# Expert order of a mixture-of-experts stage: from fixed by number to ranked on the chip by size

## The diff under test

Each expert gets a rank by its number of units. Experts 0, 1 and 2 stay in front. Of the other 29, places 3, 6, ... 27 take the nine largest, the ninth largest first and the largest last, and the two places behind each take the next smaller ones in falling order; the two smallest come last. The ranking is worked out in the routing part, with twelve more VectorE operations and two more trips through TensorE in the chain between the count and the places of the tokens. The expert at each place is written beside the control words, and SyncE reads it into a register for the address of each weight load from place 3 on. In the mixer GpSimd's four clears are issued before the last stores of states and of z in place of behind them.

```diff
--- before.py
+++ after.py
@@ -612,6 +612,12 @@
                 z_out(5)
                 gp.wait_ge(vector_once, ACST_READY)
                 gp.dma_start(acs_d.rearrange("c (h l) -> (c h) l", h=HEADS), acsT).then_inc(acs_stored, 16)
+                gp.wait_ge(mod_stored, 128)
+                gp.memset(xbl[:, 0:3], 0.0).then_inc(gpsimd_once, 1)
+                gp.wait_ge(wl_ready[0], 10)
+                gp.memset(S[0], 0.0).then_inc(gpsimd_once, 1)
+                gp.memset(BDa, 0.0).then_inc(gpsimd_once, 1)
+                gp.memset(BDx, 0.0).then_inc(gpsimd_once, 1)
                 sn_out(5)
                 sn_out(6)
                 z_out(6)
@@ -620,12 +626,6 @@
                 for b in range(2):
                     gp.wait_ge(xo_stored[b], 16 * 8)
                 gp.dma_start(zS, z_d[:, :, SEQ:TU].rearrange("k p t -> p k t")).then_inc(zS_loaded, 16)
-                gp.wait_ge(mod_stored, 128)
-                gp.memset(xbl[:, 0:3], 0.0).then_inc(gpsimd_once, 1)
-                gp.wait_ge(wl_ready[0], 10)
-                gp.memset(S[0], 0.0).then_inc(gpsimd_once, 1)
-                gp.memset(BDa, 0.0).then_inc(gpsimd_once, 1)
-                gp.memset(BDx, 0.0).then_inc(gpsimd_once, 1)
                 step(gp.tensor_tensor(xdS, xS[:, :, CONV - 1:4 * DEC:CONV],
                                       Dch[:, :].unsqueeze(2).to_broadcast([P, KT, DEC]), ALU.mult))
                 step(gp.tensor_tensor(yr, yr, xdS, ALU.add))
@@ -1450,6 +1450,8 @@
         rowidx = sb("rowidx", [P, P])
         slot_step = sb("slot_step", [P, NE])
         down_step = sb("down_step", [P, NE])
+        fixed = sb("fixed", [P, NE])
+        rank_at = sb("rank_at", [P, NE])
         lane = sb("lane", [P, 2])
         lane_int = sb("lane_int", [P, 2], I32)
         unit_of = sb("unit_of", [P, 4])
@@ -1481,6 +1483,7 @@
         gtmp = [at2(R0 + 2048 + NE * NTT * i, NTT, NE) for i in range(7)]
         gon = at(10240, 4 * NTT, EG, base=arena2).rearrange("p (a t) e -> p a t e", a=4)
         cnt = at2(10528, 6, NE)
+        key, picked, here_units, here, columns, starts = [at2(11264 + NE * i, NE, parts=NE) for i in range(6)]
         inrow = at2(0, 2 * NTT, P)
         intok = at2(R0, 2 * NTT, NBLK)
         inblk = at2(7168, 2 * NTT, NBLK)
@@ -1495,7 +1498,7 @@
         xT = at2(6784, 2, P)
         xg = [at2(9040 + DQ * b, DQ) for b in range(2)]
         idxT, idxS = [at2(9552 + NBLK * i, NBLK).bitcast(I32) for i in range(2)]
-        ctl = at2(9552 + 2 * NBLK, 4 * NBLK + 2 * NE + 1).bitcast(I32)
+        ctl = at2(9552 + 2 * NBLK, 4 * NBLK + 3 * NE + 1).bitcast(I32)
 
         def at5(off, *dims, parts=P):
             return at(off, *dims, parts=parts, base=ring)
@@ -1589,19 +1592,22 @@
         vc = sem("vector_step")
 
         tensor_once = sem("tensor_once")
-        (RANK_MM, TOKT_MM, CTL_MM, TOKS_MM) = \
-            (1, 2, 3, 4)
+        (RANK_MM, UNITS_MM, START_MM, TOKT_MM, CTL_MM, TOKS_MM) = \
+            (1, 2, 3, 4, 5, 6)
         vector_once = sem("vector_once")
-        (RSEL_READY, A_READY, RANK_READY, APART_READY, UNIT_READY, IDX_READY, CTL_READY, IDXS_READY) = \
-            (2, 4, 5, 6, 7, 8, 9, 10)
+        (RSEL_READY, A_READY, RANK_READY, HERE_READY, START_READY, APART_READY, UNIT_READY, IDX_READY, CTL_READY,
+         IDXS_READY) = (2, 4, 5, 6, 7, 8, 9, 10, 11, 12)
         scalar_once = sem("scalar_once")
         (REXP_READY,) = \
             (2,)
         gpsimd_once = sem("gpsimd_once")
-        ROWIDX_MADE, XG_ZEROED, AM_READY, PLACES_READY = 1, 2, 4, 5
+        ROWIDX_MADE, PLAN_MADE, XG_ZEROED, AM_READY, PLACES_READY = 1, 2, 3, 5, 6
         CTL_E = 4 * NBLK
         CTL_G = CTL_E + NE
         CTL_N = CTL_G + NE
+        CTL_O = CTL_N + 1
+        FIRST, EVERY = 3, 3
+        NBIG = (NE - FIRST) // EVERY
 
         SSD, LRU = 1, 0
         ORDER = [0, 1, 2, 3, NT, 4, 5, 6, 7]
@@ -1666,16 +1672,22 @@
                     if q + 1 >= 2:
                         load_x(q + 1)
 
-                def load_gate_up(x):
+                def expert_at(x):
+                    if x < FIRST:
+                        return x
+                    return sp.value_load(ctl[0:1, CTL_O + x:CTL_O + x + 1], min_val=0, max_val=NE - 1)
+
+                def load_gate_up(x, e):
                     s, w = ((x - 1) % 3, GU_AT[(x - 1) % 3]) if x else (3, 0)
                     for i, src in enumerate((w_gate, w_up)):
                         sp.dma_start(ring[:, w + 4096 * i:w + 4096 * i + 4096].rearrange("p (q f) -> p q f", q=QW),
-                                     src[0, x].rearrange("(q p c) f -> p q (c f)", q=QW, p=P)).then_inc(gu_loaded[s], 16)
-
-                def load_down(x):
+                                     src[0, bass.ds(e, 1)].rearrange("a (q p c) f -> p (a q) (c f)", q=QW, p=P))\
+                            .then_inc(gu_loaded[s], 16)
+
+                def load_down(x, e):
                     s, w = ((x - 1) % 2, DN_AT[(x - 1) % 2]) if x else (2, GU)
                     sp.dma_start(ring[:, w:w + DN].rearrange("p (c n) -> p c n", c=FF // P),
-                                 w_down[0, x].rearrange("(c p) n -> p c n", p=P)).then_inc(dn_loaded[s], 16)
+                                 w_down[0, bass.ds(e, 1)].rearrange("a (c p) n -> p (a c) n", p=P)).then_inc(dn_loaded[s], 16)
 
                 def copied_down(x):
                     return sp.value_load(ctl[0:1, CTL_E + x - 1:CTL_E + x], min_val=2, max_val=NBLK)
@@ -1684,18 +1696,19 @@
                     return sp.value_load(ctl[0:1, CTL_G + x - 1:CTL_G + x], min_val=2 * QW, max_val=QW * NBLK)
 
                 sp.wait_ge(pa_mm, NTT)
-                load_gate_up(0)
+                load_gate_up(0, expert_at(0))
                 sp.wait_ge(pb_mm, NTT)
-                load_down(0)
+                load_down(0, expert_at(0))
                 for x in (1, 2):
-                    load_gate_up(x)
-                    load_down(x)
+                    load_gate_up(x, expert_at(x))
+                    load_down(x, expert_at(x))
                 for x in range(NE):
                     sp.wait_ge(gu_loaded[(x - 1) % 3 if x else 3], 32 * ((x + 2) // 3 if x else 1))
                     sp.sem_inc(gu_here, 1)
                     if x >= 2 and x + 1 < NE:
+                        e = expert_at(x + 1)
                         sp.wait_ge(down_copied, copied_down(x - 1))
-                        load_down(x + 1)
+                        load_down(x + 1, e)
                     sp.wait_ge(dn_loaded[(x - 1) % 2 if x else 2], 16 * ((x + 1) // 2 if x else 1))
                     sp.sem_inc(dn_here, 1)
                     if x == 0:
@@ -1703,14 +1716,15 @@
                         sp.wait_ge(tensor_once, TOKS_MM)
                         for b, n in ((0, 5), (1, 4)):
                             sp.wait_ge(xp1_stored[b], 16 * n)
-                        load_gate_up(3)
+                        load_gate_up(3, expert_at(3))
                         for t in range(2):
                             sp.dma_start(xf[t], xp1_d[t * P:(t + 1) * P, :]).then_inc(xf_loaded[t], 16)
                     if x >= 1 and x + 3 < NE:
+                        e = expert_at(x + 3)
                         chunks = copied_gate_up(x)
                         sp.wait_ge(gate_copied, chunks)
                         sp.wait_ge(up_copied, chunks)
-                        load_gate_up(x + 3)
+                        load_gate_up(x + 3, e)
                     if x == NE - 3:
                         chunks = copied_gate_up(x)
                         sp.wait_ge(gate_copied, chunks)
@@ -1761,6 +1775,18 @@
                 for e in range(2):
                     step(gp.memset(down_step[:, e::2], float(DN_AT[e % 2] - DN_AT[(e + 1) % 2])))
                 gp.tensor_copy(lane[:, 0:1], lane_int[:, 0:1]).then_inc(gpsimd_once, 1)
+                big_at = rowint[:, 0:NBIG]
+                small_at = rowint[:, 32:32 + (EVERY - 1) * NBIG].rearrange("p (i j) -> p i j", i=NBIG)
+                middle = rank_at[:, FIRST:FIRST + EVERY * NBIG].rearrange("p (i j) -> p i j", i=NBIG)
+                step(gp.iota(big_at, pattern=[[-1, NBIG]], base=FIRST + NBIG - 1, channel_multiplier=0))
+                step(gp.iota(small_at, pattern=[[EVERY - 1, NBIG], [1, EVERY - 1]], base=FIRST + NBIG, channel_multiplier=0))
+                step(gp.tensor_copy(rank_at[:, :], eidx[:, :]))
+                step(gp.tensor_copy(middle[:, :, 0], big_at))
+                step(gp.tensor_copy(middle[:, :, 1:EVERY], small_at))
+                step(gp.tensor_scalar(fixed[:, :], eidx[:, :], -1.0, float(NE - 1), ALU.mult, ALU.add))
+                for e in range(FIRST - 1):
+                    step(gp.memset(fixed[:, e:e + 1], 2.0 ** 17 * (FIRST - e)))
+                gp.memset(fixed[:, FIRST - 1:FIRST], 2.0 ** 17).then_inc(gpsimd_once, 1)
 
                 gp.memset(ySs, 0.0).then_inc(ysd_zeroed, 1)
                 gp.memset(ysD4, 0.0).then_inc(ysd_zeroed, 1)
@@ -2123,6 +2149,12 @@
```

(31 more changed lines are left out.)

## The computation

```python
lg = vf @ w_rg + b_rg                       # 4 groups
g_sel = jnp.argmax(lg, axis=-1)
le = (vf @ w_re + b_re).reshape(T, 4, 8)    # 32 experts
le_sel = jnp.take_along_axis(le, g_sel[:, None, None], axis=1)[:, 0]
top_v, top_i = lax.top_k(le_sel, 2)
gate = pg[g_sel] * jax.nn.softmax(top_v, axis=-1)
eid = (g_sel[:, None] * 8 + top_i).reshape(-1)
...
def expert_block(args):
    xb, e = args
    hb = jax.nn.silu(xb @ w_gate[e]) * (xb @ w_up[e])
    return hb @ w_down[e]
...
ys = ypad[dest] * gw_s[:, None]
return jnp.zeros((T, D), v.dtype).at[tok_s].add(ys)
```

## Baseline

| what | value |
| --- | --- |
| time, median of 3 runs | 1575.79 us (1575.51 to 1576.97) |
| profiled execution: its time / span | 1590.03 us / 1588.3 us |
| PE busy | 1383.2 us (87%) |
| VectorE busy | 945.4 us (60%) |
| ScalarE busy | 571.9 us (36%) |
| granted TensorE clock, mean | 0.943 |
| unit matmuls, L2156 / L2174 | 5248 / 2624, that is 82 units of 64 and 32 |
| expert weights, three tensors | 32 loads of 2048.0 KB each |

### Its profile

How to read it: one execution, slowest core, us unless ns; L and a number is a source line. 1 busy time by engine, 2 the same in 40 slices (tenths; PEclk the granted TensorE clock), 3 DMA queues, 4 the chain that set the end, 5 groups by cost and what they waited for, 6 DMA issues and landing times.

```text
span 1588.3 us, 37042 instructions
## 1 busy us (share of the span) xinstructions
PE 1383.2 (87%) x13481; PEld 1028.0 (65%) x13481; DVE 945.4 (60%) x1688; ACT 571.9 (36%) x886; POOL 301.2 (19%) x316
## 2 busy tenths in 40 slices
PE   5799999989999997899997389999989999986664
PEld 4688989979888886686786355555545555553331
DVE  6755645768989898876776643423352423443439
ACT  4322223435566656531231032413341413342323
POOL 4000002210000001000000133343333333332310
PEclk8899999999999998999998599999999999998787
DMA  9666306543334435632236798985999768989953
GB/s 288 202 233 236 121 27 199 178 149 108 122 108 142 143 114 207 224 120 69 83 120 245 285 355 340 366 319 192 401 402 392 305 236 331 382 345 407 367 198 154
DMA packets 169582, 365.83 MB, mean 230 GB/s; under 512 B 16040, under 2 KB 94944, under 8 KB 166312
## 3 DMA queue, kind: packets, MB, share of 16 engines
q1 hardware_dynamic: 150616, 308.72, 53.2%
q0 software_dynamic: 18320, 54.08, 9.7%
q10 hardware_dynamic: 576, 2.10, 0.4%
HBM read 324.06 MB, written 45.63 MB: 233 GB/s over the span
## 4 chain that ended last, share of the span: by engine, by line
PE 39%; DVE 7%; issue 5%; DMA 3%; ACT 3%; DVEq 2%; SPq 2%; ACTq 0%; POOLq 0%
PE PS L2156 16%; PE PS L2031 10%; PE PS L2174 6%; DMA ring<-in_w_down_dram 3%; ACT ring L1966 2%; PE PS L2165 2%; PE PS L2144 1%; DVE big L2226 1%; PE PS L2062 1%; PE PS L2097 1%; SPq L1672 1%; DVE ring L2567 1%; DVEq L2491 1%; DVE ring L2572 1%; PE PS L2054 1%
## 5 line engine op out<-in xcount | busy, mean ns | idle before, releaser
L939 PE MATMUL PS<-big 128*128 128x344 f32 x2592 | 426.4, 325 | 1.7 <-DVE big L1192 1.7
L939 PEld LDWEIGHTS PS<-big 128*128 128x128 f32 x2592 | 415.4, 191 | 10.4 <-issue 6.7
L2156 PE MATMUL PS<-ring,arena 128*32 128x256 f32 x5248 | 324.9, 393 | 14.5 <-DVE arena L2472 12.4
L2156 PEld LDWEIGHTS PS<-ring,arena 128*32 128x32 f32 x5248 | 182.8, 113 | 132.6 <-issue 46.2
L1966 ACT ACTIVATE ring<-ring 128x1024 f32 x124 | 121.3, 1046 | 136.9 <-SPq L1695 82.7
L1807 POOL DMA_INDIRECT arena<-v_d,icur x84 | 97.0, 1154 | 336.5 <-DVE icur L2484 248.2
L2174 PE MATMUL PS<-ring,arena 128*32 128x256 f32 x2624 | 159.0, 382 | 1.0 <-DVE arena L2480 1.0
L2501 DVE COPY ring<-ring 128x1024 f32 x124 | 78.1, 690 | 97.1 <-SPq L1695 40.9
L1815 POOL DMA_INDIRECT f_d<-arena,scur x82 | 124.6, 1519 | 59.0 <-issue 35.4
L2472 DVE COPY arena<-PS 128x256 f32<-128x256 f32 x82 | 34.6, 422 | 134.3 <-PE PS L2144 134.3
L2174 PEld LDWEIGHTS PS<-ring,arena 128*32 128x32 f32 x2624 | 77.7, 109 | 53.0 <-DVE arena L2480 1.2
(11 more groups left out here) (441 smaller groups left out, 1867.9 us busy)
## 6 DMA issues: line engine op xcount, KB each, us to landing
ring<-in_w_gate_dram SPq DMA_DIRECT2D x32, 2048.0 KB, 10.6
ring<-in_w_up_dram SPq DMA_DIRECT2D x32, 2048.0 KB, 15.7
ring<-in_w_down_dram SPq DMA_DIRECT2D x32, 2048.0 KB, 9.1
arena<-in_w_ada_dram SPq DMA_DIRECT2D x16, 1024.0 KB, 6.6
arena<-in_w_in_dram SPq DMA_DIRECT2D x20, 512.0 KB, 8.0
upper<-in_w_ada_dram SPq DMA_DIRECT2D x8, 1024.0 KB, 11.9
upper<-in_w_in_dram SPq DMA_DIRECT2D x16, 512.0 KB, 3.8
arena<-acs_d SPq DMA_DIRECT2D x8, 1024.0 KB, 4.9
```

The lines of the kernel that those rows point to most:

```text
L939: mm = pe.matmul(PS[:, 3 * b + a, 0:CU], wss[b][:, i, k, :], us[:, j, k, a * CU:(a + 1) * CU], start=(k == 0 and (i, j) == PARTS[0]), stop ...
L2156: mm = pe.matmul(PS[32 * g:32 * g + 32, 3, 0:FH], xT[:, c, CAP * q:CAP * q + CAP], wcur[:, w:w + FH], start=(q == 0 and c == 0), stop=(q = ...
```

## Forecast, written ahead of the run

Expert stage, 607 us: TensorE (about 530 us) and weight DMA (495 us) stand close but take turns. Fewer waits -50 us, ranking +7, registers and clears nothing: -43, of which 38 kept, giving 1538 us, range 1515 to 1562.

## On the chip

The edit hardly moved the run time (-0.45%).

| kernel | time, median | ratio to before, 95% interval |
| --- | --- | --- |
| before | 1576.37 us (15 runs) | 1 |
| after | 1569.55 us (15 runs, 1565.24 to 1574.45) | 0.9955 (0.9946 to 0.9965) |

The change made the kernel 6.8 us faster, clear of noise, where 38 us were forecast; the time lies outside the range of 1515 to 1562 us. Two numbers of the page of after: PE (TensorE) is busy 1372.4 us, and its granted clock is 0.948 on average.

What follows compares the result with a forecast made beforehand.

Steps and rivals of the forecast that it cites:

- Some 75 us of the stage are waits for weights: Expert stage, 607 us: TensorE and the weight DMA take turns, so some 75 us are spent waiting for weights.
- wait for weights: Expert stage, chain of waits before the change: one wait for weights was read as 24.43 us long.
- The DMA runs full and TensorE starves: Late in the expert stage: the DMA runs at 1.03 and TensorE starves; no separate size given.
- Two thirds of the waits go, 50 us: Expert stage: the new order removes two thirds of the waits, -50 us; 20 to 25 us of waits remain.
- One large and two small take about 8 units: Expert stage, new order: such a triple takes 50 us of TensorE beside 47 us of weights; the ring holds what lies between.
- Ranking adds 7 us: Ahead of the first unit: twelve VectorE operations of about 0.22 us, two TensorE trips of at most 2.44 us each, +7 us.
- Registers are read before the waits: nothing: Register reads for the weight loads: they come before the waits and cost nothing.
- The moved clears: nothing, GpSimd is in no chain there: Mixer, GpSimd's clears issued earlier: no effect, since GpSimd is in no chain there.
- The other side: only the ranking remains, 1583 us: Expert stage: ring too short for small experts, waits return elsewhere, only 7 us of ranking remain, 1583 us; slower given 0.05.

## Looking back

### Why the prediction was wrong

The main cause of the measured outcome: the new order was worth only 5.1 us in place of 50, because it took away the late weights but set experts of one unit side by side, where SyncE's word that the next weights are there and VectorE's copies of weights come too late; the 6.8 us of ranking ate those 5.1 us, and the gain that was measured came from the moved clears, 8.9 us when they are moved alone. In times: before 1576.37 us, clears alone 1567.83, clears and ranking with the old order 1574.65, the whole change 1569.55. That the kernel became faster at all, as forecast, is luck: it came from a term that the prediction had put at nothing.

In what follows a unit is up to 32 tokens of one expert, a place is an expert's position in the order, and the loss of an expert is what it takes beyond TensorE's 6.26 us a unit.

- "Some 75 us of the stage are waits for weights": mis-sized. In the order by number the experts of places 3 to 30 did lose 75.9 us, but this holds the copies at each expert too, which the prediction had counted apart. Full DMA and a wait for SyncE's word stand together at eight of them only, which hold 54.3 us. At the last six of these (42.9 us) the weights were late: the DMA share was 1.03, and when SyncE told one turn earlier, places 24 to 30 lost 42.4 us after 42.2. At the other two that early word took some of the loss away (7.6 to 4.2 us and 3.7 to 2.5). Much of the rest is a chain on VectorE at the two-unit experts, which take 14.9 us or more in the old order as in the new, 12.5 at the pace. With half of the weight bytes left out they took as long in the new order; with VectorE's copy of the down weights cut from 2.29 to 0.23 us six of the eight took 13.4 to 14.2 us. The "wait for weights" of 24.43 us was a transfer and not a wait of TensorE, which worked in part of it (12.67 us of the 20 from 1460 us on).
- "The DMA runs full and TensorE starves": so it was late in the stage of the kernel before, where the row was read, but a full DMA is no sign of it elsewhere. In the changed kernel, where the transfers fell from a share of 1.03 to 0.60, PE's busy time in the same 40 us went from 35.90 to 35.28 us, and the whole took 1565.97 us in one run, within the runs of the changed kernel. There the DMA was full without anyone waiting for it.
- "Two thirds of the waits go, 50 us": wrong, the step that failed. The late weights did go: leaving out half of the bytes in the changed kernel brought next to nothing. But the sum of losses fell from 75.9 to 67.8 us only, and the time by 5.1 us. The order put one-unit experts side by side, and ten of them lost 2.9 to 6.4 us each, where one between larger neighbours had lost 0.3 to 0.4. Two loops hold them. SyncE waits for a copy, issues a load, waits again, issues two more, and only then tells of the next weights; when it told one turn earlier, the changed kernel fell from 1569.55 to 1552.57 us and the losses of the one-unit experts from 37.1 to 22.9 us, while the same edit in the old order gave nothing (1566.99 against 1567.83). VectorE copies the down weights of one expert and the up weights of a later one in the same unit, between reads of control words; with the down copy cut short, which also lets SyncE go on sooner, the one-unit experts lost 20.7 us, the two-unit experts 16.7 in place of 24.8, and the kernel took 1541.21 us in one run. The gain was thus turned into new waits, not lost to bytes.
- "One large and two small take about 8 units": true as a mean, not of the triples. The trace has 3, 2 and 2 units in the first three and 9, 1 and 1 in the last, so the small ones are two-unit experts in the first half (held by VectorE) and one-unit pairs in the second (held by SyncE and VectorE).
- "Ranking adds 7 us": right in size, 6.8 us by medians, but not by its terms. From the first routing operation to the last control word VectorE took 39.0 us with ranking and 33.7 without, 5.3 more, and the two trips through TensorE left it idle for 0.65 and 0.92 us, where up to 2.44 each had been reckoned. More was lost behind the routing, which the prediction did not have. In one profile of each kernel TensorE stood 4.61 in place of 2.63 us before its second unit, as SyncE's word came later, and then took 5.63 in place of 3.66 us for the same 64 products.
- "Registers are read before the waits: nothing": small, but not nothing in the chain. At a pair of one-unit experts the waits are already met, and the read stands between SyncE's issues, from 1197.72 to 1198.24 us, some 0.5 us. The load for place 3 is issued 0.99 us after the read behind the wait began. The kernel with ranking and registers but the old order was 6.8 us behind the clears alone, and these reads are in that number.
- "The moved clears: nothing, GpSimd is in no chain there": wrong, and a second step that failed; they gave 8.9 us. In the first scan chunk VectorE waited 8.87 us for a clear on GpSimd, and PE stood idle for 7.93 us before its first transposes (L1038). The clears take 1.5 us, but they were queued on GpSimd behind its waits for the stores of states and of z. Moved ahead of those, they ran 42 us earlier and the pause was 1.92 us.
- "The other side: only the ranking remains, 1583 us": of this the core was nearer than the forecast, as most waits did come back in another form; it was not the ring that was short, and the clears turned the sign.

### What to carry to other kernels

Before a full transfer queue is called the limit, ask who waits for it: a stage may run with the DMA at 1.03 and gain next to nothing when the bytes are halved (1569.55 to 1565.97 us here). When work is reordered to feed an engine better, look at the loops that hand out the permissions (here one engine that waits, issues and tells in turn, and one that copies, reads registers and multiplies in turn) and ask whether their turn still fits the shortest piece of work that will now stand next to another such piece. And a clear or another small operation in a queue can hold a start by the waits that stand ahead of it in the same queue, whatever it takes itself.

### What the runs showed of the hardware that was not expected

A two-unit expert takes 15.0 or 16.7 us in the changed kernel, and the difference is TensorE's clock. Before the first gate and up products behind such an expert TensorE stands for about 2 us; the 64 products then took 5.35 us in one case and 3.66 in the next. Timeline of PE in after, and two stretches:

```profile
1030.52 5.35 PE L2188 MATMUL PS<-ring,arena 128*32 128x256 f32 x64 [1.98 <-DVE arena L2525]
...
1047.25 3.66 PE L2188 MATMUL PS<-ring,arena 128*32 128x256 f32 x64 [1.92 <-DVE arena L2525]
```

```profile
1030.50:1035.90 5.40, 5.38 (x65) 3.39 (x66) 0.41 (x2) 0.00 (x0) 2.04 (x2) 0.68 1.03 412
1047.20:1050.90 3.70, 3.65 (x65) 2.45 (x65) 0.43 (x2) 0.00 (x0) 2.04 (x2) 1.00 1.03 413
```

The granted clock is 0.68 in the first stretch and 1.00 in the second, after pauses of 1.98 and 1.92 us: the engine stood partly at 1.2 and not 2.4 GHz, and the expert cost 1.7 us more. Nine of the 82 units of this run had slow products of this kind, eight of them in places 3 to 30, where the time above 3.66 us makes some 15 of the 67.8 us lost. The Trainium skill (TensorE: Matmul & The Clock Gate, Part 1: The HAM clock gate) says that there are these two levels, that the low one is the idle engine's, and that the point of change varies from run to run. The trace agrees on the levels, with 5.35 beside 3.66 us for the same work; how the point of change moves between runs was not measured.

Reading registers is not free either. Before the down copy and the up copy of a two-unit expert VectorE stood 2.24 and 2.19 us, about as long as the copy of 4096 columns itself (2.29 us), while its queue read control words into registers one after the other. Two of these reads from the chain of after, each with the register operation behind it:

```profile
1020.91 0.30 DVEq L2562
...
1021.25 0.19 DVEq L2562
...
1021.62 0.32 DVEq L2563
...
1021.98 0.19 DVEq L2563
```
